# Five constant tables issued from GpSimd's queue in place of SyncE's, in a hybrid retention and sliding-window layer

## The chip, the cores and the metric

One Trainium2 chip; the kernel runs on all 8 of its cores. Each core computes 128 of the 1024 tokens, with no exchange between the cores. The metric is the time of one execution on the device in microseconds (us), which is that of the slowest core. Before the change it is 250.15 us, the median of 3 runs (249.69 to 250.16).

## The reference

One encoder layer over 1024 tokens of width 1024, all in float32. Cut to what matters:

```python
def hybrid_token_mixer(x, pos, w_in, w_out, sinks):
    rq, rk, rv, rg, aq, ak, av = jnp.split(x @ w_in, IN_SPLITS, axis=-1)
    y_ret = retention(rq, rk, rv, rg, pos)          # rotary, intra-chunk scores * decay,
                                                    # recurrent state over chunks, RMS norm, silu gate
    y_att = sliding_window_sink_attention(aq, ak, av, sinks, pos)   # partial rotary, softmax with sinks
    return jnp.concatenate([y_ret, y_att], axis=-1) @ w_out

mix = hybrid_token_mixer(h, positions, w_in, w_out, attn_sinks)
h = layer_norm(ALPHA * h + mix, ln1_g, ln1_b)
h = layer_norm(ALPHA * h + conv_ffn(h, w_up, conv_w, conv_b, w_down), ln2_g, ln2_b)
h = h + sigmoid(h @ w_ple_gate) * (p @ w_ple_proj)
```

The positions enter as angles (position times an inverse frequency), whose sine and cosine rotate queries and keys. The decays of the retention depend on the distance of two tokens.

## The kernel before

Each engine's program is written out by hand, with semaphores between them; no scheduler moves anything. Buffers are fixed places in the on-chip memory: 14 slots of 128 x 2048 float32 (1 MB each) through which the weights and earlier tokens pass as "units", in the order of a table.

**The lead stage.** The first product, over 8 slices k = 0 to 7 of the model width, computes four things of a window of 256 tokens: the retention keys (line 420, weights `rk`), the attention keys (line 425) and the attention values (line 429, both from weights `akv`). Its three operands `rk`, `akv` and the window of tokens `xw` are 1 MB each and come in 5 pieces, cut at k = 0, 1, 2, 4, 6, 8. Pieces 0 and 1 hold one slice (128 KB, rows of 1 KB), pieces 2, 3 and 4 hold two (256 KB, rows of 2 KB). TensorE waits for a piece of `rk` and `xw` ahead of line 420 of slice 0, 1, 2, 4 or 6, and for the piece of `akv` ahead of line 425 of the same slice. A name such as akv3 below is piece 3, which holds slices 4 and 5.

Two queues bring the pieces. SyncE (SP, lines 344 and 346) issues rk0, rk1, akv1, rk2, then the positions `posi` and the angle constants `cst_a` (lines 348, 349), rk3, akv3, rk4. ScalarE (ACT, lines 808 and 810) issues xw0, akv0, xw1, xw2, akv2, xw3, xw4, akv4. Behind its pieces SP goes on alone with whole units (line 341), 1 MB each with rows of 8 KB: `rq`, the first part of `cst_b` (query and key decays, line 351), `aq0`, `aq1`, `rg0`, `rg1`, then `small` (line 354: masks, sinks, norm gains) and the rest of `cst_b` (line 355: identity and decay table), `rv0`, `rv1`, and the earlier tokens.

**Behind it.** Line 387 projects the five units rq, aq0, aq1, rg0, rg1, 32 matmuls each. Line 393 is the values, 459 the attention scores, 380 to 382 the products over the earlier tokens, each from three float32r parts. VectorE turns positions and constants into sine and cosine (lines 1019 to 1052), rotates (from line 1063), and waits for `small` ahead of the softmax. The identity in `cst_b` serves the transposes, first in the middle of the earlier tokens' products. The output product is line 613, the feed-forward line 679.

GpSimd (POOL) has little to do: 7 fills (line 1429), then it waits for the rest of `cst_b` (line 1432), makes two small copies and, near the end, one reciprocal root.

Of the kernel before, what the change touches and what calls it, by code (L numbers as in the profile page):

```python
# [53 lines left out]
B_IDENT = B_KDEC_PRE + PRE_T * RET_HEADS  # L54
B_DECAY = B_IDENT + P
B_DECAY_H = B_DECAY + RET_HEADS * P
B_END = B_DECAY_H + RET_HEADS * HALO
# [40 lines left out]
def build(nc, lead, xw, x_units, w_units, cst_a_in, cst_q_in, cst_b_in, small_in, pos_in, conv_in, ln2, pT_in, out):  # L98
# [3 lines left out]
    with ctx:  # L102
# [15 lines left out]
        def sem(name):  # L118
            return ctx.enter_context(nc.semaphore(name))
# [7 lines left out]
        cst_a, cst_b = sb("cst_a", [A_END]), sb("cst_b", [B_END])  # L127
        small = sb("small", [S_END])
# [24 lines left out]
        posi, pos = sb("posi", [WIN + PRE_T], mybir.dt.int32), sb("pos", [WIN + PRE_T])  # L153
# [84 lines left out]
        def before(u):  # L238

            return next((v for v in reversed(UNITS[:UNITS.index(u)]) if SLOT[v] == SLOT[u]), None)  # L240
# [5 lines left out]
        def unit(u, shape, buffer=slots):  # L246
# [7 lines left out]
        cst_a_s, cst_q_s, cst_b_s, pos_s, small_s, conv_s, pT_s, gains_s = (  # L254
            sem(n) for n in ("cst_a", "cst_q", "cst_b", "pos", "small", "conv", "pT", "gains"))
# [77 lines left out]
        @block.sync  # L333
        def _(sp):
            def load(u):
                if before(u):

                    sp.wait_ge(*last_use(before(u)))
                src = x_units[PREVIOUS.index(u)] if u in PREVIOUS else w_units[SHARED.index(u)]
                size = UNIT // 2 if u == "x3" else UNIT  # L340
                sp.dma_start(slots[SLOT[u]][:, 0:size], src[:, 0:size]).then_inc(unit_in[SLOT[u]], 16)

            for j in range(len(LEAD_CUTS) - 1):
                sp.dma_start(lead_tile("rk", j), lead_part("rk", j)).then_inc(lead_in["rk"][j], 16)
                if j % 2:
                    sp.dma_start(lead_tile("akv", j), lead_part("akv", j)).then_inc(lead_in["akv"][j], 16)
                if j == 2:
                    sp.dma_start(posi[:, :], pos_in).then_inc(pos_s, 16)
                    sp.dma_start(cst_a[:, :], cst_a_in).then_inc(cst_a_s, 16)
            load("rq")  # L350
            sp.dma_start(cst_b[:, 0:B_IDENT], cst_q_in).then_inc(cst_q_s, 16)
            for u in ("aq0", "aq1", "rg0", "rg1"):
                load(u)
            sp.dma_start(small[:, :], small_in).then_inc(small_s, 16)
            sp.dma_start(cst_b[:, B_IDENT:B_END], cst_b_in).then_inc(cst_b_s, 16)
            for u in UNITS[UNITS.index("rv0"):UNITS.index("kx")]:
                if u not in OTHERS:
                    load(u)
            sp.dma_start(pT[:, :, :], pT_in).then_inc(pT_s, 16)
            sp.dma_start(conv[:, :, :], conv_in).then_inc(conv_s, 16)  # L360
            for u in UNITS[UNITS.index("out3"):]:
                load(u)
            sp.wait_ge(l_var, 1)
            sp.wait_ge(l_h, Z_LAST.start)
            sp.wait_ge(l_h_last, 1)
            sp.dma_start(ple_w[:, :], w_units[SHARED.index("ple")]).then_inc(ple_s, 16)
            sp.wait_ge(o_done, 3)
            sp.dma_start(gains[:, :, :], ln2).then_inc(gains_s, 16)
            for n, cols in enumerate(PIECES):
                sp.wait_ge(gt_add, n + 1)  # L370
                sp.dma_start(out[:, cols], o[:, cols]).then_inc(out_s, 16)
            sp.wait_ge(out_s, 16 * len(PIECES))
# [1049 lines left out]
        @block.gpsimd  # L1422
        def _(pool):
            G = nc.gpsimd
            fills = [(ones_rms[:, :], 1.0 / RET_V), (akT[:, :, :], 0.0), (rqT[:, :, :, :], 0.0),
                     (ones_ln[:, :], 1.0 / MODEL), (minus_half[:, :], -0.5),
                     (eps_rms[:, :], RMS_EPS), (eps_ln[:, :], LN_EPS)]
            for dst, value in fills:
                G.memset(dst, value).then_inc(filled, 1)
            pool.wait_ge(filled, FILLS)  # L1430
            pool.wait_ge(cst_b_s, 16)
            G.tensor_scalar(alpha_ident[:, :], ident, ALPHA, None, ALU.mult).then_inc(alpha_s, 1)
            pool.wait_ge(alpha_s, 1)


            def split_lo(dst, src, hi):

                return G.tensor_tensor(dst, src, hi.bitcast(fp32), ALU.subtract)

            def unit_lo(u, hi):  # L1440
                return split_lo(parts[SLOT[u]][:, :], slots[SLOT[u]][:, :], hi)

            pool.wait_ge(v_s, 1)
            G.tensor_copy(v_even[0:CHUNK, :], av[0:CHUNK, 1, :]).then_inc(v_even_s, 1)
            G.tensor_copy(v_even[CHUNK:P, :], av[CHUNK:P, 0, :]).then_inc(v_even_s, 1)
            pool.wait_ge(v_even_s, 2)

            pool.wait_ge(n_var, 1)  # L1450
            G.tensor_tensor(rstd2[:, :], var2[:, :], minus_half[:, :], ALU.pow).then_inc(n_rstd, 1)
# [113 lines left out]
```

## Time and profile before

| | |
|---|---|
| median of 3 runs | 250.15 us |
| the profiled execution | 249.98 us |
| its span, first to last instruction, slowest core | 248.4 us |
| spans of the 8 cores | 247.0 to 248.4 us |
| TensorE (PE) busy | 241.3 us, 97% of the span |
| VectorE (DVE) busy | 174.8 us, 70% |
| ScalarE (ACT) busy | 107.7 us, 43% |
| GpSimd (POOL) busy | 3.5 us, 1% |
| moved by the DMA engines | 64.52 MB, 260 GB/s in the mean |

The profile is of core 1, the slowest, unless a row names another core. Times count from the start of the span. The chain of waits follows the work that ended last back from the last instruction; a row gives the start, the length and what it was, and "issue" or "SPq L344" is the time in which a queue issued. In the list of transfers, the last number of a row is the median time from issue to landing. A DMA issue counts from the start of the issuing instruction.

### The profile page before, as it was taken

How to read it: one execution, taken by the hardware profiler on the slowest of the kernel's cores; microseconds unless marked ns; L12 is line 12 of the kernel's file. 1: busy time of each engine (PE TensorE's matmuls, PEld its weight loads, DVE VectorE, ACT ScalarE, POOL GpSimd, SP SyncE). 2: the span in 40 equal slices, each digit the busy share in tenths (PEclk: the TensorE clock that was granted, in tenths of full speed). 3: DMA queues.
4: the chain of work that ended last, by engine and by line, in shares of the span. 5: the costliest groups of instructions: out<-in, count | busy, mean ns of one | idle time of the engine just before them, and what ended most of it. 6: DMA issues, size and time to landing. Idle time of an engine off the chain costs nothing.

```text
span 248.4 us, 5441 instructions; the slowest of 8 cores (247.0 to 248.4 us)
## 1 busy us (share of the span) xinstructions
PE 241.3 (97%) x1868; PEld 226.2 (91%) x1868; DVE 174.8 (70%) x373; ACT 107.7 (43%) x220; POOL 3.5 (1%) x15
## 2 busy tenths in 40 slices
PE   7799999999999999999999999999999999999995
PEld 7589999789989999999999999999999999997784
DVE  0078986787799778175788677777777787777723
ACT  0222313798441119503664554465456454461251
POOL 2000020000000000000000000000000000000000
PEclk9999999999999999999999999999999999999999
DMA  5999999992369999999268899999999999960002
GB/s 124 284 355 339 334 369 335 321 331 87 75 198 257 306 299 335 351 339 330 100 248 270 255 315 324 344 302 317 314 311 303 334 327 295 350 219 3 1 0 84
DMA packets 12218, 64.52 MB, mean 260 GB/s; under 512 B 1696, under 2 KB 3360, under 8 KB 5024
## 3 DMA queue, kind: packets, MB, share of 16 engines
q1 hardware_dynamic: 10656, 62.08, 76.5%
q10 hardware_dynamic: 1536, 2.10, 2.7%
q8 instruction: 15, 0.25, 0.4%
q14 instruction: 11, 0.09, 0.2%
HBM read 63.25 MB, written 0.52 MB: 257 GB/s over the span
## 4 chain that ended last, share of the span: by engine, by line
PE 82%; DMA 7%; DVE 6%; SPq 2%; issue 1%; ACT 1%; DVEq 0%; ACTq 0%
PE bank L679 30%; PE bank L387 7%; PE bank L613 6%; PE bank L688 4%; DMA slot<-lead 4%; PE bank L697 4%; PE bank L690 4%; PE bank L380 4%; DMA slot<-w_units 3%; PE bank L382 3%; PE bank L381 3%; PE bank L393 3%; DVE slot L1235 2%; PE bank L759 1%; PE bank L760 1%; PE bank L766 1%
## 5 line engine op out<-in xcount | busy, mean ns | idle before, releaser
L679 PEld LDWEIGHTS bank<-hT,slot 128*128 128x128 f32 x672 | 78.4, 190 | 2.1 <-issue 0.4
L679 PE MATMUL bank<-hT,slot 128*128 128x130 f32 x672 | 78.7, 275 | 0.2 <-ACT hT L944 0.2
L1346 DVE SCALAR_TENSOR_TENSOR conv_ab<-bank,conv,conv_ab 128x128 f32<-128x128 f32 x84 | 29.4, 349 | 17.1 <-ACT conv_ab L964 12.7
L1011 DVE TENSOR_TENSOR down_lo<-slot,down_hi 128x1024 fp32r<-128x1024 f32 x22 | 26.8, 1216 | 0.1
L964 ACT ACTIVATE conv_ab<-bank,conv 128x128 f32<-128x128 f32 x42 | 19.1, 456 | 14.7 <-PE bank L679 14.4
L801 ACT ACTIVATE down_hi<-slot 128x1024 fp32r<-128x1024 f32 x22 | 23.1, 1049 | 3.9 <-DMA slot<-w_units 3.9
L801 ACT ACTIVATE part<-slot 128x512 fp32r<-128x512 f32 (+3 forms) x21 | 17.7, 845 | 8.5 <-DMA slot<-lead 8.5
L976 ACT ACTIVATE conv_ab<-conv_ab 128x128 f32<-128x128 f32 x22 | 6.9, 312 | 31.5 <-DVE conv_ab L1346 31.5
L1011 DVE TENSOR_TENSOR part<-slot,part 128x512 fp32r<-128x512 f32 (+3 forms) x21 | 20.1, 964 | 0.0
L688 PE MATMUL bank<-down_hi,g_hi 128*128 128x512 f32 x44 | 19.1, 435 | 0.0
L387 PE MATMUL bank<-slot,slot 128*128 128x130 f32 x160 | 18.0, 275 | 0.0
L387 PEld LDWEIGHTS bank<-slot,slot 128*128 128x128 f32 x160 | 17.9, 191 | 0.0
L690 PE MATMUL bank<-down_lo,g_hi 128*128 128x512 f32 x44 | 17.2, 391 | 0.0
L613 PE MATMUL bank<-mixT,slot 128*128 128x130 f32 x128 | 15.0, 275 | 0.3 <-DVE slot L1235 0.3
L613 PEld LDWEIGHTS bank<-mixT,slot 128*128 128x128 f32 x128 | 14.7, 191 | 0.6 <-issue 0.5
L697 PE MATMUL bank<-down_hi,g_lo 128*128 128x512 f32 x44 | 14.1, 397 | 0.0
L380 PE MATMUL bank<-k_hi,part 128*128 128x256 f32 x48 | 13.6, 283 | 0.0
L381 PE MATMUL bank<-k_lo,part 128*128 128x256 f32 x48 | 13.6, 283 | 0.0
L382 PE MATMUL bank<-k_hi,part 128*128 128x256 f32 x48 | 13.5, 281 | 0.0
L382 PE MATMUL bank<-part,part 128*128 128x256 f32 x48 | 13.5, 281 | 0.0
L1222 DVE TENSOR_REDUCE w_sums<-slot 128x8 f32<-128x2048 f32 x4 | 9.0, 2282 | 2.8 <-DMA slot<-w_units 2.8
L420 PE MATMUL bank<-slot,slot 128*128 128x256 f32 x32 | 8.9, 405 | 1.5 <-DMA slot<-xw 1.5
(232 smaller groups left out, 401.9 us busy)
## 6 DMA issues: line engine op xcount, KB each, us to landing
slot<-w_units SPq DMA_DIRECT2D x48, 1024.0 KB, 10.5
slot<-x_units SPq DMA_DIRECT2D x6, 1024.0 KB, 29.5
slot<-lead SPq DMA_DIRECT2D x4, 256.0 KB, 10.3
ple_w<-w_units SPq DMA_DIRECT2D x1, 1024.0 KB, 14.5
gains<-ln SPq DMA_DIRECT2D x1, 1024.0 KB, 16.5
slot<-xw ACTq DMA_DIRECT2D x3, 256.0 KB, 9.9
slot<-lead ACTq DMA_DIRECT2D x2, 256.0 KB, 9.7
slot<-x_units SPq DMA_DIRECT2D x1, 512.0 KB, 5.3
```

Of the source, the lines that this page charges most:

```text
L380: mm(dst, a_hi, b_hi, start=first, stop=False)
L381: mm(dst, a_hi, b_lo, start=False, stop=False)
L382: return mm(dst, a_lo, b_hi, start=False, stop=last)
L387: last = mm(dst, w(k), x(k), start=k == 0, stop=k == NK - 1)
L613: ins = mm(bank(OUT_BANK[n])[:, i * QW:(i + 1) * QW], w[:, k, (m % 2) * P:(m % 2 + 1) * P], mixT[:, k, :], start=first and k == heads[0] a ...
L679: last = mm(dst, w[:, part, k, :], x[:, k, :], start=k == 0, stop=k == NK - 1)
L688: mm(bank(D_BANK[half]), g_hi[:, f % 4, :], down_hi[:, f % 3, cols], start=False, stop=False, skip_group_check=True)
L690: mm(bank(D_BANK[half]), g_hi[:, f % 4, :], down_lo[:, f % 3, cols], start=False, stop=False, skip_group_check=True)
L697: return mm(bank(D_BANK[half]), g_lo[:, f % 4, :], down_hi[:, f % 3, cols], start=False, stop=f == NF - 1, skip_group_check=True)
L801: return A(dst, src, ACT.Copy)
L1011: return V.tensor_tensor(dst, src, hi.bitcast(fp32), ALU.subtract)
L1346: last = V.scalar_tensor_tensor(out=c, in0=u, scalar=par[:, 2 - back:3 - back], in1=c, op0=ALU.mult, op1=ALU.add)
```

## The change

SyncE loses five transfers, and GpSimd issues the same five, behind its fills and ahead of its first wait. Source, destination and semaphore of each stay as they are.

```diff
@@ sync engine @@
                 if j % 2:
                     sp.dma_start(lead_tile("akv", j), lead_part("akv", j)).then_inc(lead_in["akv"][j], 16)
-                if j == 2:
-                    sp.dma_start(posi[:, :], pos_in).then_inc(pos_s, 16)
-                    sp.dma_start(cst_a[:, :], cst_a_in).then_inc(cst_a_s, 16)
             load("rq")
-            sp.dma_start(cst_b[:, 0:B_IDENT], cst_q_in).then_inc(cst_q_s, 16)
             for u in ("aq0", "aq1", "rg0", "rg1"):
                 load(u)
-            sp.dma_start(small[:, :], small_in).then_inc(small_s, 16)
-            sp.dma_start(cst_b[:, B_IDENT:B_END], cst_b_in).then_inc(cst_b_s, 16)
@@ gpsimd @@
             for dst, value in fills:
                 G.memset(dst, value).then_inc(filled, 1)
+            pool.dma_start(posi[:, :], pos_in).then_inc(pos_s, 16)
+            pool.dma_start(cst_a[:, :], cst_a_in).then_inc(cst_a_s, 16)
+            pool.dma_start(cst_b[:, 0:B_IDENT], cst_q_in).then_inc(cst_q_s, 16)
+            pool.dma_start(small[:, :], small_in).then_inc(small_s, 16)
+            pool.dma_start(cst_b[:, B_IDENT:B_END], cst_b_in).then_inc(cst_b_s, 16)
             pool.wait_ge(filled, FILLS)
             pool.wait_ge(cst_b_s, 16)
```

SP's order at the start of the program, before against after (slot_51 is `rk`, slot_43 `akv`, slot_44 `rq`, slots 45 to 48 `aq0` to `rg1`):

```order
 L344 DMA slot_51<-lead 128x256 x2
 L346 DMA slot_43<-lead 128x256
-L344 DMA slot_51<-lead 128x512
-L348 DMA posi<-pos_in 128x262
-L349 DMA cst_a<-cst_a_in 128x34
-L344 DMA slot_51<-lead 128x512
+L344 DMA slot_51<-lead 128x512 x2
 L346 DMA slot_43<-lead 128x512
 L344 DMA slot_51<-lead 128x512
 L341 DMA slot_44<-w_units 128x2048
-L351 DMA cst_b<-cst_q_in 128x288
 L341 DMA slot_45<-w_units 128x2048
```

rk3, akv3, rk4 and the unit rq each stand two places further ahead in SP's queue, and aq0 three.

GpSimd's order in the changed kernel, from its fourth fill to its first instruction that waits:

```order
L1423 MEMSET ones_ln 128x128
L1423 MEMSET minus_half 128x1
L1423 MEMSET eps_rms 128x1
L1423 MEMSET eps_ln 128x1
L1424 DMA posi<-pos_in 128x262
L1425 DMA cst_a<-cst_a_in 128x34
L1426 DMA cst_b<-cst_q_in 128x288
L1427 DMA small<-small_in 128x24
L1428 DMA cst_b<-cst_b_in 128x648
L1431 TENSOR_SCALAR alpha_ident<-cst_b 128x128 [waits filled,cst_b]
```

The five transfers come right behind the fills, with no wait ahead of them. The orders of TensorE, VectorE and ScalarE are the same as before.

## Rows read from the trace of the kernel before

**Rows 1.** Spans and granted clock by core: the slowest and the fastest core.
```profile
core 1: 248.4 us, clock 1.000
core 4: 247.0 us, clock 0.998
```

**Rows 2.** Chain of waits, core 1, 0 to 24 us: start, length, what.
```profile
3.37 0.43 SPq L349
...
3.84 1.65 SPq L344
...
5.53 10.23 DMA slot<-lead
...
15.90 0.67 PE bank L425 x2
...
22.24 1.79 PE bank L387 x16
```

**Rows 3.** Chain of waits, core 1, 75 to 121 us.
```profile
80.11 8.22 DMA slot<-w_units
...
98.11 2.92 PE bank L613 x24
```

**Rows 4.** Transfers in the lead stage: size, us to landing (posi, cst_a, akv2, rk3).
```profile
posi<-pos_in SPq DMA_DIRECT2D x1, 131.0 KB, 8.2
cst_a<-cst_a_in SPq DMA_DIRECT2D x1, 17.0 KB, 9.7
slot<-lead ACTq DMA_DIRECT2D x1, 256.0 KB, 8.8
slot<-lead SPq DMA_DIRECT2D x1, 256.0 KB, 10.6
```

**Rows 5.** The same, later: akv4, akv3, rq, aq0, by their issues.
```profile
slot<-lead ACTq DMA_DIRECT2D x1, 256.0 KB, 10.5
slot<-lead SPq DMA_DIRECT2D x1, 256.0 KB, 10.2
slot<-w_units SPq DMA_DIRECT2D x1, 1024.0 KB, 12.6
slot<-w_units SPq DMA_DIRECT2D x1, 1024.0 KB, 15.7
```

**Rows 6.** Transfers of the whole span, the list by size.
```profile
cst_b<-cst_b_in SPq DMA_DIRECT2D x1, 324.0 KB, 22.8
...
swapped<-rk_raw ACTq DMA_DIRECT2D x4, 64.0 KB, 7.4
...
cst_b<-cst_q_in SPq DMA_DIRECT2D x1, 144.0 KB, 12.3
```

**Rows 7.** Timeline of TensorE, core 1: slice 2's line 425, behind akv2.
```profile
11.92 0.67 PE L425 MATMUL bank<-slot,slot 128*128 128x256 f32 x2
```

**Rows 8.** Timeline of TensorE, core 0: the first matmuls of line 387.
```profile
21.48 2.73 PE L387 MATMUL bank<-slot,slot 128*128 128x130 f32 x23
```

**Rows 9.** Windows of 2 us, core 1: last DMA share of the time and GB/s.
```profile
4.00:6.00 2.00, 2.00 (x9) 1.82 (x9) 0.00 (x0) 0.00 (x0) 0.00 (x0) 1.00 0.74 110
...
12.00:14.00 2.00, 2.00 (x12) 1.82 (x13) 0.75 (x3) 0.00 (x0) 0.00 (x0) 1.00 1.03 351
```

**Rows 10.** Timeline, core 1: start, length, engine, line, tiles.
```profile
2.35 0.10 POOL L1429 MEMSET eps_ln<- 128x1 f32 x1
...
5.66 0.98 ACTq L810 DMA_DIRECT2D slot<-lead  x1
...
7.12 0.62 SPq L341 DMA_DIRECT2D slot<-w_units  x1
...
13.14 0.30 DVE L1019 CAST pos<-posi 128x262 f32<-128x262 int32 x1 [13.14 <-DMA cst_a<-cst_a_in]
```

**Rows 11.** Timeline, core 1, 28 to 80 us: rotated queries ready, scores begin.
```profile
36.60 0.49 DVE L1093 TENSOR_TENSOR aqT<-by_cos,by_sin 128x128 f32<-128x128 f32 x2
...
43.40 1.92 PE L459 MATMUL bank<-akT,aqT 128*128 128x128 f32 x12
```

## The prediction

> **What bounds the kernel now.** I read the cores first: 247.0 to 248.4 us, the clock at full speed [rows 1]. Core 1 is the slowest, so its chain of waits comes next. It begins in the queues: SP issues lead pieces, `posi` and `cst_a` (two issues, 0.43 us each and 0.04 between), then stands 1.65 us in the issue of rk3, and akv3, issued at 5.53, lands 10.23 us later [rows 2]. From 15.90, where line 425 of slice 4 begins behind akv3, TensorE runs without a gap, and the projections of line 387 follow at 22.24 [rows 2]. Later the chain leaves TensorE once: at 80.11 a slot that its own matmuls have freed is refilled, and VectorE's sums bring it back at 98.11 [rows 3]. The refill waits for TensorE, so a later lead stage moves it too. Whatever shifts the start of line 387 shifts the end by as much. The other cores say the same: core 0 begins line 387 at 21.48 [rows 8], core 1 at 22.08 (the chain's 22.24 is where it takes over from the slice before), and core 1 ends last. So the question is when the lead pieces land once there are three queues.
>
> **How two queues share now.** Landing is issue plus time. `posi`, issued at 2.90, lands at 11.1, `cst_a`, issued at 3.37, at 13.1 [rows 2, 4]: 17 KB take 2.0 us behind 131 KB. akv2 on ACT's queue lands at 11.7 or 11.8 (TensorE takes it at 11.92 [rows 7]), akv3 at 15.8, akv4, issued at 5.66, at 16.2 [rows 5, 10]. Count the places: `posi` is SP's fifth transfer and akv2 ACT's fifth, akv3 SP's eighth and akv4 ACT's eighth. Each pair lands within 0.6 us of the other, though the pairs differ much in bytes. Every transfer has 128 rows, so I read it as turns: the engines alternate between the queues row by row, whatever a row's length. `cst_a` costs SP's queue a turn as long as that of a 256 KB piece. Small transfers on ACT's queue beside SP's rows of 8 KB bear this out: 64 KB took 7.4 us each [rows 6]. Bytes set the pace: with pair 5 1667 KB have landed, with pair 8 2964 KB, so 1297 KB in 4.5 us, 288 KB per us; rq, at 7.12 plus 12.6 = 19.7 [rows 5, 10], closes 4244 KB, 366 KB per us from there.
>
> The Trainium skill, DMA: Bandwidth & Descriptors, section Queues, rings and completion order, has it as a rule: each engine goes round the queues that have work, packet by packet. By that rule, the trace agrees (11.1 beside 11.7, 15.8 beside 16.2).
>
> **The change, part by part.**
>
> *Issues off SP.* Ahead of rk3 fall two issues, 2 x 0.47 = 0.94 us. That is the most that it can give, and only as far as issuing, not moving, is the limit. The 1.65 us in rk3's issue says that the queue was full, so I take 0 for the sum and keep 0.94 as a bound. Three more issues go behind rk4, where SP is far ahead of the landings (15.7 us for aq0 [rows 5]): nothing.
>
> *SP's places move up.* rk3 becomes fifth and akv3 sixth. These gates get looser: TensorE will not wait for them. But ACT's places do not move, and now longer rows stand beside them: rk3's 256 KB beside akv2 in place of `posi`'s 131 KB, and, last, rq beside akv4 in place of akv3.
>
> *GpSimd's queue.* Its last fill starts at 2.35 [rows 10], so its first transfer goes out near 2.5. The trace has no DMA issue of GpSimd. Its nearest rows are SP's, 0.43 unhindered and 1.65 held up [rows 2]: all five are out between 4.6 and 10.7 us. That is inside the lead stage either way. A page's price: the Trainium skill, DMA: Bandwidth & Descriptors, section Latency and other measured facts, gives about 1 us to the first byte for this path against 0.6; by it the sum would not move. The five carry 131 + 17 + 144 + 12 + 324 = 628 KB [rows 4, 6] (the 12 from the order, 128x24). Before, 148 KB of them were ahead of the last lead piece, so 480 KB are new there.
>
> *Gate 1, akv2.* With all three queues in step, its fifth turn closes 256 x 3 + 512 x 2 + 131 + 17 + 144 = 2084 KB instead of 1667: 417 / 288 = 1.4 us later, 13.2. With only `posi` and `cst_a` served by then 273 KB, 0.9 us; with none of GpSimd's 125 KB, 0.4 us. From this gate to line 387 there are 9.9 us of work with no wait: 0.67 [rows 2] + 0.44 here, five slices of 1.75 each (15.90 to 22.24 is 3.6 slices). Without a later gate line 387 would start between 12.3 + 9.9 = 22.2 and 13.3 + 9.9 = 23.2; I take 22.8. Against 22.2: +0.6, bounds 0 to +1.0.
>
> *Gate 2, akv4.* TensorE wants it for line 425 of slice 6, 7.2 us behind gate 1: at 20.1. It now stands turn by turn beside rq, whose rows are 8 KB. rq closes 3072 + 628 + 1024 = 4724 KB, 480 more than before: 480 / 366 = 1.3 us later, 21.0. akv4 lands one or two rows ahead of it in step, so 20.5 to 21.0; out of step, behind GpSimd's bytes alone, 16.2 + 480 / 288 = 17.9, and it costs nothing. I take 20.5, since places 5 and 8 kept step before. With 0.14 to take it up, 1.1 for the rest of slice 6 and 1.75 for slice 7, line 387 starts at 23.5: +1.3 in all (not on top of gate 1). With 21.0 it is +1.8.
>
> *What hides the rest.* VectorE starts the angles at 13.14 behind `cst_a` [rows 10]; they now come some 2 us earlier. That gives nothing: its rotated queries are ready at 37.1, TensorE wants them at 43.40 [rows 11], and these 6.3 us are also what covers late positions. The rest of `cst_b`, issued behind rg1, took 22.8 us [rows 6] with its first need in the middle of the earlier tokens' products; it only comes earlier, and the small table with it. aq0 landed at 24.3 (an issue at 8.6 plus 15.7 [rows 5]) for a need at 22.2 + 3.6 = 25.8. It now has 336 KB more ahead of it, 0.9 us, and its need moves by 1.3: hidden; should TensorE not move, 0.6 us of cover are left. From rv0 on, the bytes ahead are what they were.
>
> Sum: 249.98 + 1.3 = 251.3 for the profiled execution, which stands 0.17 under the median; **251.4 us** against 250.15. This case's own range is 250.6 (gate 1 alone) to 252.2.
>
> **The rivals.**
>
> *A. The saved issues show.* From 4 to 6 us the engines moved only 110 GB/s at 0.74 of their time, against 351 at 12 to 14 [rows 9]: GpSimd's bytes could fall into that hole and cost the pieces nothing. Then akv3 comes up to 0.94 us sooner, and the limit is akv2 as it stands: 11.92 + 9.9 = 21.8, or -0.5 us. 249.7 us. For it: akv3's gate is on core 1's chain, with two of the removed issues in it. Against: akv2 has SP's longer rows beside it even then, and 480 KB are more than the hole. The Trainium skill, in its front page (Trainium Kernel Development and Optimization, section Key Constraints), says that several issuing engines save only the sequencer's issue time; by that rule alone this rival is all that there is, to be had in part.
>
> *B. Nothing.* ACT's queue runs ahead of rq instead of in step, so gate 2 is idle, and the hole takes most of GpSimd's bytes, so gate 1 moves by the 0.4 us of rk3's rows: 22.2 again, 250.2 us. Against: both pairs that could be read kept step.
>
> *C. Late tables.* GpSimd's issues, or its queue beside 8 KB rows (7.4 us for 64 KB [rows 6]), bring `posi` and `cst_a` so late that the angles bind. It decides where they land past 13.1 + 6.3 = 19.4 us; from there each us costs one. At 22 us it is 2.6, so 252.8. Against: the first two are issued by 6 us in the dearest reading, ahead of any 8 KB row.
>
> **How the numbers follow.** Forecast 0.62, A 0.15, B 0.18, C 0.05. A measurement of this kernel tells about 0.2%, 0.5 us, from no change. A alone is faster, 0.15. B and a sliver of the forecast are the same, 0.2. The rest, 0.65, is slower. The range takes B in, reaches to A's middle at 249.7, and up to 252.5, past the forecast's upper bound, with part of C.
>
> **What would show it.** Right: line 425 of slice 2 starts about 1 us later than 11.92; slice 4 begins with no wait; akv4 lands past 19, near rq, and slice 6 waits for it; line 387 starts near 23.5 on most cores; `cst_a` lands ahead of 13.1. Wrong in gate 2: akv4 lands before 19 and slice 6 doesn't wait. Wrong altogether: akv2 no later than 11.8 and line 387 at 22.2 or sooner. Something else again would be a wait of VectorE for `cst_a` past 19 us, or a gap of TensorE between 24 and 80 us.

## The result, and the profile after

The changed kernel takes 254.69 us, median of 4 runs (253.38 to 255.09), against 250.16 us (249.69 to 250.83) of the kernel before on the same chip. The ratio is 1.0179, 95% interval 1.0156 to 1.0202: slower by 4.5 us, where 1.3 us were forecast. The sign was right. The time lies outside the range of the prediction. In some executions of any of these kernels the cores of one die show a granted clock of 0.82 to 0.89 and the time is 271 to 288 us; medians, ratios and intervals leave these out, and one of e1 at 257.48 us.

The profiled run took 255.09 us. Its list of spans and granted clock by core, in full:

```profile
core 0: 251.6 us, clock 0.993
core 1: 252.3 us, clock 0.986
core 2: 252.1 us, clock 0.985
core 3: 251.4 us, clock 0.993
core 4: 253.5 us, clock 0.985
core 5: 251.6 us, clock 0.991
core 6: 252.3 us, clock 0.993
core 7: 250.8 us, clock 1.000
```

All cores are longer than before, by 3.5 to 6.5 us, and seven of eight no longer have TensorE's full clock in the mean [rows 1]. The slowest is core 4, and its chain of waits (start, length, what; line numbers are 6 lower than before) has the place:

```profile
2.95 11.63 DMA slot<-lead
14.71 1.19 PE bank L419 x2
15.90 0.86 PE bank L423 x4
16.76 1.71 PE bank L414 x4
...
24.08 0.87 PE bank L414 x4
...
27.56 17.87 PE bank L381 x160
...
85.40 8.28 DMA slot<-w_units
...
103.47 2.92 PE bank L607 x24
```

Two things stand here. The chain comes out of the lead piece akv2, which ends TensorE's wait at 14.71. And the four matmuls of line 414 take 1.71 us at 16.76 and 0.87 at 24.08: the same work, twice as long. Beside core 1 of the kernel before, the second product phase at line 607 begins at 103.47 for 98.11 [rows 3], 5.4 later, and the projections (line 381, before 387) at 27.56 for 22.24 [rows 2], 5.3 later. Core 4 itself began its projections at 21.19 before:

```profile
21.19 3.07 PE L387 MATMUL bank<-slot,slot 128*128 128x130 f32 x26
```

It begins them at 27.40 now, 6.2 later, and its span is 6.5 longer (253.5 for 247.0 [rows 1]). Nearly all of the loss is made ahead of the projections. The timeline of TensorE on core 4 shows it piece by piece; what stands in brackets is the idle time ahead and what ended it:

```profile
11.10 1.10 PE L414 MATMUL bank<-slot,slot 128*128 128x256 f32 x4 [1.04 <-DMA slot<-xw]
14.71 1.19 PE L419 MATMUL bank<-slot,slot 128*128 128x256 f32 x2 [2.51 <-DMA slot<-lead]
15.70 1.06 PE L423 MATMUL bank<-slot,slot 128*128 128x128 f32 x4
...
27.40 2.85 PE L381 MATMUL bank<-slot,slot 128*128 128x130 f32 x24
```

The same stretch in windows of 2 us (the seventh number after the bounds, ahead of the DMA share, is the granted clock):

```profile
10.00:12.00 2.00, 0.96 (x5) 0.68 (x4) 0.18 (x1) 0.00 (x0) 0.00 (x0) 1.00 1.02 275
12.00:14.00 2.00, 0.20 (x1) 0.00 (x0) 1.67 (x6) 0.00 (x0) 0.00 (x0) 1.00 0.98 255
14.00:16.00 2.00, 1.29 (x4) 1.14 (x5) 1.68 (x4) 0.00 (x0) 0.00 (x0) 0.52 1.03 341
16.00:18.00 2.00, 2.00 (x8) 1.73 (x8) 1.78 (x3) 0.00 (x0) 1.17 (x1) 0.50 0.98 362
18.00:20.00 2.00, 2.00 (x9) 1.73 (x8) 1.79 (x3) 1.17 (x1) 0.04 (x1) 0.50 1.02 375
20.00:22.00 2.00, 2.00 (x10) 1.72 (x10) 1.79 (x3) 0.74 (x1) 0.00 (x0) 0.77 0.97 327
22.00:24.00 2.00, 2.00 (x15) 1.84 (x14) 1.68 (x3) 0.00 (x0) 0.00 (x0) 1.00 1.05 342
```

TensorE is idle through nearly all of 12 to 14, and from 14 to 21 it has a clock of 0.50: 1.2 GHz, the lower of its two levels. Eight matmuls fall into 16 to 18 us, 15 into 22 to 24. The other six cores that lost clock show 0.50 in like windows, for 3.4 or 6.8 us each (2 us times what a window lacks of 1.00, doubled, summed). The DMA engines meanwhile move 255 GB/s from 12 to 14, against 351 on core 1 before [rows 9].

The transfers, by their issues (size, us to landing; akv2, then rq and akv4):

```profile
slot<-lead ACTq DMA_DIRECT2D x1, 256.0 KB, 11.6
...
slot<-w_units SPq DMA_DIRECT2D x1, 1024.0 KB, 17.8
slot<-lead ACTq DMA_DIRECT2D x1, 256.0 KB, 18.2
```

akv2, issued at 2.95, took 11.6 us for 8.8 [rows 4]. akv4 took 18.2 for 10.5 and rq 17.8 for 12.6 [rows 5]: they land at 23.5 and 22.8, side by side. GpSimd's queue, from the timeline of core 4, with VectorE's first use:

```profile
2.39 0.75 POOL L1424 DMA_DIRECT2D posi<-pos_in  x1
3.13 0.55 POOL L1425 DMA_DIRECT2D cst_a<-cst_a_in  x1
...
4.72 0.56 POOL L1428 DMA_DIRECT2D cst_b<-cst_b_in  x1
...
11.82 0.30 DVE L1013 CAST pos<-posi 128x262 f32<-128x262 int32 x1 [11.82 <-DMA cst_a<-cst_a_in]
```

All five are out by 5.3 us, at about 0.55 us each behind a first of 0.75, and the angles begin 1.3 us earlier than before [rows 10], which gives nothing, as predicted.

The one core that kept its clock, core 7, shows the kernel without that loss. In its timeline TensorE waits three times after 13 us:

```profile
13.51 0.67 PE L419 MATMUL bank<-slot,slot 128*128 128x256 f32 x2 [1.80 <-DMA slot<-lead]
...
17.10 1.10 PE L414 MATMUL bank<-slot,slot 128*128 128x256 f32 x4 [0.73 <-DMA slot<-xw]
...
22.44 0.67 PE L419 MATMUL bank<-slot,slot 128*128 128x256 f32 x2 [0.76 <-DMA slot<-lead]
...
25.13 2.06 PE L381 MATMUL bank<-slot,slot 128*128 128x130 f32 x17
```

These are akv2, the window piece xw3, and akv4. Of the cores whose clock fell only 3 and 6 still wait for akv4 (0.45 and 0.78 us): on the others TensorE comes to slice 6 later than akv4. So three things were at work: a late akv2 (gate 1 of the prediction), a late akv4 (gate 2), and the clock. The experiments take them apart.

### The profile page after: what moved, and what is told of

Read it like the earlier page. It is cut to its first block, busy times and chain, and to the rows that moved or that the text cites. A ratio compares the mean times of both kernels' runs of the same rounds, so it can differ in the third digit from the quotient of the medians.

```text
span 253.5 us, 5441 instructions; the slowest of 8 cores (250.8 to 253.5 us)
## 1 busy us (share of the span) xinstructions
PE 244.4 (96%) x1868; PEld 229.2 (90%) x1868; DVE 174.7 (69%) x373; ACT 107.4 (42%) x220; POOL 7.5 (3%) x20
## 4 chain that ended last, share of the span: by engine, by line
PE 83%; DMA 8%; DVE 6%; issue 1%; ACTq 1%; ACT 1%; DVEq 0%; SPq 0%
PE bank L673 30%; PE bank L381 7%; PE bank L607 6%; DMA slot<-lead 5%; PE bank L691 4%; PE bank L682 4%; PE bank L684 4%; PE bank L374 3%; DMA slot<-w_units 3%; PE bank L376 3%; PE bank L375 3%; PE bank L387 3%; PE bank L414 2%; DVE slot L1229 2%; PE bank L419 1%; PE bank L423 1%
## 5 line engine op out<-in xcount | busy, mean ns | idle before, releaser
L1340 DVE SCALAR_TENSOR_TENSOR conv_ab<-bank,conv,conv_ab 128x128 f32<-128x128 f32 x84 | 29.3, 348 | 16.9 <-ACT conv_ab L958 12.5
L958 ACT ACTIVATE conv_ab<-bank,conv 128x128 f32<-128x128 f32 x42 | 19.1, 454 | 15.9 <-PE bank L673 15.7
L682 PE MATMUL bank<-down_hi,g_hi 128*128 128x512 f32 x44 | 19.2, 437 | 0.0
L607 PEld LDWEIGHTS bank<-mixT,slot 128*128 128x128 f32 x128 | 14.7, 191 | 0.6 <-issue 0.6
L375 PE MATMUL bank<-k_lo,part 128*128 128x256 f32 x48 | 13.6, 283 | 0.0
L374 PE MATMUL bank<-k_hi,part 128*128 128x256 f32 x48 | 13.6, 283 | 0.0
L376 PE MATMUL bank<-k_hi,part 128*128 128x256 f32 x48 | 13.5, 281 | 0.0
L376 PE MATMUL bank<-part,part 128*128 128x256 f32 x48 | 13.5, 281 | 0.0
L414 PE MATMUL bank<-slot,slot 128*128 128x256 f32 x32 | 10.6, 465 | 1.1 <-DMA slot<-xw 1.0
## 6 DMA issues: line engine op xcount, KB each, us to landing
slot<-lead SPq DMA_DIRECT2D x4, 256.0 KB, 12.6
slot<-xw ACTq DMA_DIRECT2D x3, 256.0 KB, 13.9
```

The source lines that it names most:

```text
L374: mm(dst, a_hi, b_hi, start=first, stop=False)
L375: mm(dst, a_hi, b_lo, start=False, stop=False)
L376: return mm(dst, a_lo, b_hi, start=False, stop=last)
L607: ins = mm(bank(OUT_BANK[n])[:, i * QW:(i + 1) * QW], w[:, k, (m % 2) * P:(m % 2 + 1) * P], mixT[:, k, :], start=first and k == heads[0] a ...
L682: mm(bank(D_BANK[half]), g_hi[:, f % 4, :], down_hi[:, f % 3, cols], start=False, stop=False, skip_group_check=True)
L1340: last = V.scalar_tensor_tensor(out=c, in0=u, scalar=par[:, 2 - back:3 - back], in1=c, op0=ALU.mult, op1=ALU.add)
```

## The experiments

In what follows, landings are medians over the 8 cores of a kernel's profiled run. They are steadier than one core's. The table gathers those that the arguments need. "New KB" counts by places, as the prediction does: the transfers that land whole ahead of akv2 and did not before. "Moved" is what all queues together had moved when akv2 landed, counted from the packets (KB of 1024 bytes). The last column is how much more that is than the 2047 KB before, divided by akv2's delay; where the delay is under 1 us it is loose.

| kernel | new KB | akv2 | akv3 | akv4 | moved | KB per us |
|---|---|---|---|---|---|---|
| before | | 11.1 | 15.2 | 15.6 | 2047 | |
| after | 429, and a part of 324 | 14.0 | 16.5 | 22.5 | 2818 | 261 |
| e1_fill | as after | 13.3 | 16.3 | 22.6 | 2662 | 270 |
| e2_two_on_pool | 273 | 12.5 | 13.9 | 19.3 | 2488 | 300 |
| e3_three_on_pool | 156, and a part of 324 | 13.6 | 17.3 | 17.8 | 2750 | 280 |
| e4_sp_behind_lead | 125 | 11.8 | 12.8 | 16.4 | 2304 | 338 |
| f1_one_piece | 144 | 11.8 | 16.0 | 16.2 | 2258 | 304 |
| f2_six_pieces | 96, and a part of 48 | 11.6 | 15.7 | 16.4 | 2149 | 198 |
| h4_324_on_pool | 324 | 12.6 | 16.8 | 17.0 | 2497 | 300 |
| i2_324_on_act | 341 | 13.2 | 15.7 | 19.2 | 2690 | 301 |
| g1_akv4_on_sp | as after | 14.2 | 16.2 | 18.8 | 2876 | 269 |
| g2_akv4_fill | as after | 13.8 | 15.8 | 18.4 | 2758 | 259 |
| h2_behind_akv2 | 125 | 11.8 | 12.8 | 15.3 | 2448 | 525 |
| h3_light_partner | none | 11.0 | 14.0 | 17.1 | 2011 | |
| i1_light_mended | none | 10.9 | 13.9 | 16.3 | 1938 | |

(After: rk3 in `posi`'s place is 125 KB more; `posi`, `cst_a` and the query and key decays are 292, `small` is 12; the rest of `cst_b` lands at 16.1. In e3 it lands at 14.1, in h4 at 11.2. In f2 three to five of the six pieces have landed, four in the median.)

### The clock

**e1_fill.** The changed kernel, with eight matmuls that nobody reads in TensorE's wait for akv2.

```diff
+                if k == 2:
+                    for _ in range(8):
+                        mm(bank(6)[:, 0:P], ones_rms[:, :], ones_rms[:, :], start=True, stop=True)
                 lead_piece("akv", k)
```

> The changed kernel with 8 extra matmuls of 128x128 on a bank that is not in use, ahead of TensorE's wait for akv2. They only fill the 2 to 3 us of that wait. Theory: the changed kernel pays three things, the later akv2 (14.7 instead of 11.2 to 11.9 us), the clock at half for 4 to 7 us after the idle stretch, and the later akv4 (23.4 us). The fill removes the second alone. The granted clock stays at 1.00 on all cores, the L414 groups behind akv2 take 0.87 instead of 1.71 us, and akv4 then binds at slice 6: line 381 starts at about 26, 250 + 3.3 = 253.3 to 254.0 us. Rival, that the clock is all of the excess over the forecast: 251.5 us. Rival, that the clock does not matter: unchanged, 254.7.

Measured: ratio 1.017 (1.0122 to 1.0217), profiled run 253.54 us, spans 249.8 to 251.9. The profiled run has a clock of 0.999 or more on every core (another, of 254.79 us, has 0.987 and 0.992 on two), and yet nothing that can be told from the change itself was won. A wait on core 0 says why:

```profile
23.20 0.67 PE L422 MATMUL bank<-slot,slot 128*128 128x256 f32 x2 [1.80 <-DMA slot<-lead]
```

With a full clock TensorE reaches slice 6 sooner and waits there for akv4, on all eight cores (0.3 to 2.2 us). The loss of clock and gate 2 lie over each other. The expected range, 253.3 to 254.0, has the profiled run in it; the ratio stands for 254.3.

**g1_akv4_on_sp.** The changed kernel with akv4 issued by SP ahead of rq (and no longer by ACT).

```diff
-                if j % 2:
+                if j in (1, 3, 4):
                     sp.dma_start(lead_tile("akv", j), ...
-                if j % 2 == 0:
+                if j in (0, 2):
                     act.dma_start(lead_tile("akv", j), ...
```

> The changed kernel with akv4 issued by SP behind rk4, ahead of rq, and no longer by ACT. Theory of turns: akv4 stands beside no row of 8 KB, lands at 19 to 20 instead of 22 to 23.5 us, and slice 6 waits on no core. Gate 1 (akv2 at 13.5 to 14.7) stays as it is, and so does the clock that falls behind it on some cores. Cores at full clock start line 381 at 23.5 to 24.5 instead of 25.1 to 26 and end near 249.5 to 250.5; cores whose clock falls keep their 25.5 to 27. As the slowest of eight cores sets the time, it falls by 1 us or less: 253.5 to 254.7. Rival, that gate 2 is a matter of bytes: akv4 lands when it did, nothing changes on any core.

Measured: 254.28 us, ratio 1.017 (1.0137 to 1.0203). akv4 comes at 18.8, a little ahead of the 19 to 20 expected, and slice 6 waits on no core; the clock is 0.986 to 0.993 on six cores; line 381 begins between 23.0, on a core with full clock, and 26.8. The time is as expected.

**g2_akv4_fill.** Both edits together.

> Both repairs at once: akv4 issued by SP ahead of rq, and the 8 filling matmuls ahead of the wait for akv2. What is left of the change is gate 1 alone, akv2 at 13.3 to 14.7. Theory: no core's clock falls, slice 6 does not wait, line 381 starts at 23.2 to 24.6, spans 249.2 to 250.6, time 251.5 to 252.3 us. If it stays above 253, something else than the three parts costs.

Measured: 251.90 us, ratio 1.0079 (1.005 to 1.0108). In the profiled run line 381 begins at 23.05 to 24.20 on the eight cores, and no clock is below 0.998. As expected. The fillers do not hold the clock every time, but nearly: over five executions 2 of 40 clocks are below 0.995 (both 0.993), in g1, without them, 23 of 32.

By the middle of the ratios either repair alone gives back 0.2 us (e1's interval, 1.0122 to 1.0217, leaves room for 1.4), both together 2.5 us (1.0179 less 1.0079; with both intervals 1.6 to 3.4). What is left, 2.0 us (1.2 to 2.7), is gate 1. Core 4 of the changed kernel gives the same sums: 14.71 + 9.9 = 24.6 by gate 1, 23.5 + 0.14 + 1.1 + 1.75 = 26.5 by gate 2, and 27.4 measured. The clock costs 2.8 us beyond gate 1, but only 0.9 beyond gate 2.

### Which part of the change

**e2_two_on_pool.** The kernel before, with `posi` and `cst_a` alone on GpSimd. **e3_three_on_pool.** With the other three alone on GpSimd. The edit of e2:

```diff
-                if j == 2:
-                    sp.dma_start(posi[:, :], pos_in).then_inc(pos_s, 16)
-                    sp.dma_start(cst_a[:, :], cst_a_in).then_inc(cst_a_s, 16)
+            pool.dma_start(posi[:, :], pos_in).then_inc(pos_s, 16)
+            pool.dma_start(cst_a[:, :], cst_a_in).then_inc(cst_a_s, 16)
```

> The kernel before with only posi and cst_a issued by GpSimd; the other three stay in SP's queue. Theory of turns: rk3 stands beside akv2, two of GpSimd's turns are ahead of it: akv2 lands near 13, and rq stands beside akv4, which lands past 21 and holds slice 6. Line 387 starts at 24 to 25: 252.5 to 253.5 us. Rival, bytes alone: no byte is new ahead of the lead pieces, so 250.2 or a little less.

> The kernel before with posi and cst_a in their old places on SP, and the decays, the small table and the rest of cst_b issued by GpSimd. Theory of turns: all of the 480 KB are new ahead of the lead pieces, but the pairs stay as they were, akv4 beside akv3: only akv2 is later, 12.7 to 13.7 us, and slice 6 does not wait. Line 387 starts near 23 to 23.5: 251.0 to 252.0 us, with the clock falling on few cores or none. Rival, bytes alone: the whole of the change's cost is in these 480 KB, 254 us.

e2 measured 252.76 us, ratio 1.0104 (1.0062 to 1.0145). The time is in the expected range, but not by the expected path: akv4, now beside rq, lands with it (19.3 and 19.1), not past 21, and slice 6 waits on no core. TensorE is hardly there sooner, as gate 1 and seven us of work end at 19.3 to 21.6, and line 387 begins at 21.8 to 24.0 where 24 to 25 were expected. In the sum this was gate 1, with a core at a clock of 0.986 to 0.993 the slowest in three of four runs. e3 measured a ratio of 1.0248 (1.0203 to 1.0292), its profiled run 254.74 us, where 251 to 252 were expected: a miss. The time fits its rival better, that these 480 KB are the whole of the change's cost; gate 2 is not in it, as akv4 lands at 17.8 and slice 6 waits on one core only, 0.70 us. Its spans and clocks by core show where:

```profile
core 0: 253.2 us, clock 0.985
core 1: 249.9 us, clock 1.000
...
core 4: 249.0 us, clock 1.000
```

Core 4 is 2 us longer than before [rows 1]. Core 0 is 4 us behind it. Its windows:

```profile
12.00:14.00 2.00, 0.00 (x0) 0.00 (x0) 0.00 (x0) 0.00 (x0) 0.00 (x0) 0.82 0.83 262
14.00:16.00 2.00, 0.41 (x1) 0.44 (x2) 0.05 (x1) 0.00 (x0) 0.18 (x1) 0.50 1.02 354
16.00:18.00 2.00, 2.00 (x8) 1.73 (x8) 1.68 (x6) 0.00 (x0) 0.40 (x1) 0.50 1.07 408
```

It waited 4.15 us for akv2, to 15.59 (cores 1 to 7 began between 13.5 and 14.1), and then worked at half clock. The time is that of the slowest of eight cores, so one core whose piece comes late and whose clock falls behind that wait sets it. A sum with the median landing misses this. The length of the wait alone does not tell whose clock falls: in this run core 1 waited 2.62 us and kept 1.000, core 7 waited 1.70 and had 0.993.

### SyncE's places without a third queue

**e4_sp_behind_lead.** No GpSimd: `posi` and `cst_a` are issued by SP right behind rk4.

```diff
-                if j == 2:
-                    sp.dma_start(posi[:, :], pos_in).then_inc(pos_s, 16)
-                    sp.dma_start(cst_a[:, :], cst_a_in).then_inc(cst_a_s, 16)
+            sp.dma_start(posi[:, :], pos_in).then_inc(pos_s, 16)
+            sp.dma_start(cst_a[:, :], cst_a_in).then_inc(cst_a_s, 16)
             load("rq")
```

> The kernel before with nothing on GpSimd; posi and cst_a go to SP behind all lead pieces, ahead of rq. Theory of turns: rk3 beside akv2 makes it 0.4 us later (12.1), posi and not rq stands beside akv4, akv3 and rk3 come 1.5 to 2 us earlier, so slice 4 does not wait. Line 387 starts at 21.7 to 22.2, and the angles start near 18, within the 6.3 us that cover them: 249.8 to 250.5 us, the same. Rival, that SP's saved issues ahead of rk3 count: 249.2 to 249.7. Rival, that taking posi out of its place is what costs: 251 or more.

Measured: 249.81 us, ratio 1.0003 (0.9981 to 1.0025): the same, as forecast. rk3 is issued 0.95 us sooner and akv3 gains 2.4 us; akv2, with longer rows beside it, loses 0.8, and line 387 starts where it did (21.6 for 21.5, medians). So the two issues taken off SP bring no time; what they would be worth with akv2 where it was is not told apart.

**h1_three_late.** e4, and the other three on GpSimd behind a wait for akv4.

```diff
+            pool.wait_ge(lead_in["akv"][4], 16)
+            pool.dma_start(cst_b[:, 0:B_IDENT], cst_q_in).then_inc(cst_q_s, 16)
+            pool.dma_start(small[:, :], small_in).then_inc(small_s, 16)
+            pool.dma_start(cst_b[:, B_IDENT:B_END], cst_b_in).then_inc(cst_b_s, 16)
```

> The kernel with posi and cst_a on SP behind the lead pieces (e4), and the other three tables issued by GpSimd behind a wait for akv4, when the lead stage is over. Theory: a third queue costs only while lead pieces are under way, so this is e4 again, 249.6 to 250.3 us, the same as before. Rival, that GpSimd's path costs in itself: 251 or more.

Measured: 250.15 us, ratio 1.0004 (0.9989 to 1.0018). These three tables on GpSimd's queue cost nothing once the lead stage is over. The harm of the change is in when the bytes come.

### The price of a byte ahead of akv2

**f1_one_piece**, **f2_six_pieces**, **h4_324_on_pool.** The kernel before, with one table alone on GpSimd: the 144 KB of query and key decays in one transfer, the same in six of 48 columns, and the 324 KB of the rest of `cst_b`. The edit of f2 (VectorE waits for all six):

```diff
-            sp.dma_start(cst_b[:, 0:B_IDENT], cst_q_in).then_inc(cst_q_s, 16)
+            for n in range(6):
+                cols = slice(n * B_IDENT // 6, (n + 1) * B_IDENT // 6)
+                pool.dma_start(cst_b[:, cols], cst_q_in[:, cols]).then_inc(cst_q_s, 16)
```

> The kernel before, with the 144 KB of decays (cst_q) alone on GpSimd's queue, in one transfer with rows of 1152 bytes. One turn of a third queue and 144 KB new ahead of akv2: by bytes 0.5 us, by turns about 0.5 to 0.8. The median of akv2's landings over the 8 cores goes from 11.3 to about 11.9.

> The same 144 KB on GpSimd's queue in six transfers, rows of 192 bytes. Theory, that the third queue costs by its turns and short rows beside its bytes: akv2 lands 1.5 us or more later than in the kernel with one piece, 13.2 to 14.5. Rival, that only bytes count: the same 11.9 as with one piece.

> The kernel before with the 324 KB of the rest of cst_b alone on GpSimd's queue, one transfer, rows of 2592 bytes. In the prediction a new byte ahead of akv2 cost 1 us per 288 KB; the runs so far say 1 us per 180 KB. akv2's median landing, 10.9 before, is then 12.0 by the first and 12.6 to 12.7 by the second, and the bytes moved from 10 to 14 us fall from 321 GB/s toward 275 by the second.

akv2 came at 11.8, 11.6 and 12.6 (11.1 before); the times were 250.84, 250.47 and 251.35 us, one run each, the first two within the spread of the kernel before beside them (249.66 to 251.18). In f2 four whole transfers of GpSimd, 96 KB, stood ahead of akv2 and cost 0.5 us, in f1 one of 144 KB cost 0.7. Priced by the transfer that is 0.13 and 0.7; and f2 is nowhere near the 13.2 to 14.5 that a price by turns gave it. So what GpSimd's queue takes from the others goes by bytes, not by its count of transfers. h4, 1.5 us later, lies between the two prices that were tried, and so does its rate from 10 to 14 us, 299 GB/s for the expected 321 or 275.

**i2_324_on_act.** The same 324 KB, issued by ACT right ahead of akv2, to see whether the price is that of GpSimd's queue.

```diff
+                if j == 2:
+                    act.dma_start(cst_b[:, B_IDENT:B_END], cst_b_in).then_inc(cst_b_s, 16)
                 if j % 2 == 0:
                     act.dma_start(lead_tile("akv", j), ...
```

> The kernel before with one edit: the rest of cst_b, 324 KB, is issued by ACT right ahead of akv2 instead of by SP behind rg1. akv2 is then ACT's sixth transfer, beside SP's sixth, cst_a. It tells what 324 KB ahead of akv2 cost on a queue that an engine with hardware-fed descriptors already uses, against 1.5 us (12.4 against 10.9, medians of 8 cores) for the same bytes on GpSimd's queue. With cst_a's 17 KB it is 341 KB more. If bytes cost the same wherever they are queued and the high price was of the stretch (180 to 215 KB per us), akv2 lands 1.6 to 1.9 later, at 12.5 to 12.8. If the price of 288 KB per us holds for bytes on the old queues and the third queue is dearer, it lands at 12.0 to 12.2. Line 425 of slice 2 waits accordingly; the time is 251.0 to 252.0 us.

akv2 at 13.2, 2.1 us late, above the range of either reading. The time was 253.01 us, also above the range, with a clock of 0.991 to 0.993 on six cores; TensorE had waited 1.6 to 2.9 us at slice 2. So the high price is not GpSimd's: counted by places the new bytes cost 1 us per 160 KB here (341 in 2.1 us), and 216 on GpSimd (h4). akv2's new place in ACT's queue, the sixth beside `cst_a`, is part of it. In bytes moved (the table) the price is the same for both, 301 and 300 KB per us: 643 KB more here, 451 in h4.

The moved bytes, as means over the 8 cores of the GB/s column of the windows:

| us | 4 to 6 | 6 to 8 | 8 to 10 | 10 to 12 | 12 to 14 | 14 to 16 |
|---|---|---|---|---|---|---|
| before | 135 | 244 | 279 | 292 | 350 | 366 |
| after | 151 | 236 | 285 | 262 | 287 | 353 |
| i2_324_on_act | 153 | 232 | 298 | 258 | 329 | 373 |

The slow stretch at 4 to 6 is hardly filled by the new bytes (151 for 135), with any of the queues. At 11.07 us, when akv2 lands in the kernel before, the changed kernel has moved just as much (2049 KB for 2040, medians). The new bytes stood in place of others till then; what akv2 lacked was moved afterwards, at 262 to 287 GB/s. That is 256 to 280 KB per us, 3 to 11% below the prediction's 288. So the price of a byte was nearly right, and it was the count of bytes that was short. The queues on core 4, by packets and MB, from 0 to the landing of akv2, before (11.04 us):

```profile
q1 hardware_dynamic: 925, 0.93, 36.9%
q10 hardware_dynamic: 858, 1.18, 36.6%
```

and after (14.57 us):

```profile
q1 hardware_dynamic: 889, 1.25, 30.7%
q10 hardware_dynamic: 847, 1.16, 28.6%
q0 software_dynamic: 233, 0.63, 17.9%
```

q1 is SP's queue, q10 ACT's, q0 GpSimd's. In the medians over the cores 771 KB more have been moved, 552 by GpSimd's queue and 265 by SP's, and 51 fewer by ACT's, where the prediction's count of places gave 417. By places 304 KB of GpSimd's land ahead of akv2; the other 248 are of the last table, still under way. On SP's queue part of akv3 has gone too. A transfer lands with its last packet, and by then the queues have moved much of what stands behind it. That holds before the change as well (2047 KB moved, 1667 by places).

With the tables on GpSimd and on ACT alike the rate at 10 to 12 falls below 292 (262 and 258). Why, stays open.

### Repairs

**h2_behind_akv2.** g1, and GpSimd waits for akv2 ahead of its five transfers.

```diff
+            pool.wait_ge(lead_in["akv"][2], 16)
             pool.dma_start(posi[:, :], pos_in).then_inc(pos_s, 16)
```

> The change mended by two edits: GpSimd issues its five transfers behind a wait for akv2, and akv4 is issued by SP ahead of rq. SP has the weights alone. Theory: akv2 lands as in e4 (11.7 median, not 13.9), the clock falls on almost no core, akv3 lands near 14.5 to 15.5 and akv4 near 18, neither holds TensorE by more than a few tenths; cst_a lands at 15 to 17, inside the cover. Line 381 starts at 21.7 to 22.6, 250.2 to 251.0 us against 254.5. Rival, that bytes cost wherever they stand in the stage: 252 or more.

Measured: 254.73 us, ratio 1.0187 (1.0162 to 1.0212), a clear miss. The lead stage is mended (line 381 begins at 20.5 to 22.2), but on core 0 VectorE gets `cst_a` only at 20.90, issued at 13.16 beside SP's 8 KB rows, and the waits of TensorE list two new ones (total us, times, longest):

```profile
PE bank L374 <- DVE part L1005: 2.1, 1, 2.1
PE bank L453 <- DVE aqT L1087: 2.0, 1, 2.0
```

This is the prediction's rival C, late tables, made here by my own repair. The two waits are 4.1 us of the 5.5 by which core 0 is longer (253.0 for 247.5). The rest is the clock again, behind the second of them, which ends at 55.19:

```profile
56.00:58.00 2.00, 2.00 (x11) 2.00 (x11) 1.79 (x4) 2.00 (x8) 0.00 (x0) 0.50 0.49 184
```

Four of the eight cores show such a stretch of 3.4 us between 46 and 60 us.

**h3_light_partner.** The kernel before; akv2 on SP, where its place has `cst_a`'s 17 KB beside it on ACT, and `posi` last on ACT.

```diff
-                if j % 2:
+                if j in (1, 2, 3):
                     sp.dma_start(lead_tile("akv", j), ...
-                if j == 2:
-                    sp.dma_start(posi[:, :], pos_in).then_inc(pos_s, 16)
-                    sp.dma_start(cst_a[:, :], cst_a_in).then_inc(cst_a_s, 16)
@@ scalar engine @@
-                if j % 2 == 0:
+                if j in (0, 4):
                     act.dma_start(lead_tile("akv", j), ...
+                if j == 2:
+                    act.dma_start(cst_a[:, :], cst_a_in).then_inc(cst_a_s, 16)
+            act.dma_start(posi[:, :], pos_in).then_inc(pos_s, 16)
```

> A use of the turns, all on the two hardware queues: SP issues rk0, rk1, akv1, rk2, akv2, rk3, akv3, rk4; ACT issues xw0, akv0, xw1, xw2, cst_a, xw3, xw4, akv4, posi. akv2 now stands beside the 17 KB of cst_a in place of the 131 KB of posi, and every later piece is up to one place further ahead. Theory: akv2 lands at 10.3 to 10.7 (median 10.9 before), akv3 at about 13.9 (15.2), line 387 starts at 20.6 to 21.2 on the median core (21.5), the angles start near 17 under cover: 249.2 to 249.8 us, faster than before by 0.2 to 0.4%. Rival, that order within the stage doesn't matter: 250.1.

Measured: ratio 1.0131 (1.0099 to 1.0163), a miss again, for the same reason: akv2 and akv3 land at 11.0 and 14.0, about as meant, but `posi`, ACT's last transfer beside rq, lands at 19.6. On core 0:

```profile
19.75 0.30 DVE L1019 CAST pos<-posi 128x262 f32<-128x262 int32 x1 [19.75 <-DMA posi<-pos_in]
...
43.96 2.00 PE L456 MATMUL bank<-akT,aqT 128*128 128x128 f32 x12 [1.75 <-DVE aqT L1093]
...
54.05 0.35 PE L377 MATMUL bank<-part,x_hi 128*128 128x256 f32 x1 [2.05 <-DVE part L1011]
```

Core 0 kept its clock (250.3 us). Cores 1, 3 and 4 did not, again at 55 to 60 us, and core 4 is the slowest with 253.3.

**i1_light_mended.** The same with akv4 on SP too, so that `posi` stands beside rk4, a lead piece.

```diff
-                if j in (1, 2, 3):
+                if j >= 1:
                     sp.dma_start(lead_tile("akv", j), ...
-                if j in (0, 4):
+                if j == 0:
                     act.dma_start(lead_tile("akv", j), ...
```

> The kernel before with akv1 to akv4 all on SP (SP's order: rk0 rk1 akv1 rk2 akv2 rk3 akv3 rk4 akv4, then rq), and on ACT xw0 akv0 xw1 xw2 cst_a xw3 xw4 and last posi. It is the run with the light partner, mended in the one place where that run failed: posi is now ACT's eighth transfer and stands beside a lead piece (rk4), not beside rq's rows of 8 KB. If the theory of pairs by number is right, akv2 lands near 10.9 (median of the 8 cores), akv3 near 14.0 and posi near 15.5, well ahead of the 19.4 past which late angles bind; VectorE waits for posi to 15 or 16, TensorE has no wait behind the lead stage at the lines of the scores and of the earlier tokens' products, line 387 starts at 20.6 to 21.6, and the time is 249.2 to 250.0 us, ratio 0.996 to 1.000. If the waits of that run came from akv2 and cst_a having changed places rather than from posi's landing, the time stays at 251 to 253.5. Rival of no gain: akv4, now SP's ninth and behind everything, lands past 17 and gives the gain of akv2 back: 250.0 to 250.5.

Measured: 249.52 us against 250.08, ratio 0.9978 (0.996 to 0.9997), over 12 runs. `posi` lands at 15.7 and akv4 at 16.3, and the projections start at 20.3 to 21.3. This is the only version that measured faster than both kernels, if only by 0.2%, with an interval that just leaves out no change. The lead stage gains 0.8 us (projections at 20.7 for 21.5, medians), of which some 0.55 arrive. On core 3, the slowest, `posi` is taken at 16.53 and the products over the earlier tokens already wait:

```profile
PE bank L417 <- DMA slot<-xw: 2.3, 1, 2.3
...
PE bank L377 <- DVE part L1011: 0.5, 1, 0.5
```

## Why the prediction came out short

*What bounds the kernel, and no change behind the lead stage.* Right. On core 4 the start of the projections moved by 6.2 us and the span by 6.5.

*Issues off SP, 0.* Right: e4, which takes the two issues from ahead of rk3, is the same as before to 0.2%. Rival A fell with the result, and so did B.

*Places in step.* Right for SP and ACT in the main: transfers of the same place land within 1.2 us of each other in every kernel (rk3 and akv2: e4 11.4 and 11.8, e2 12.3 and 12.5; rq and akv4: after 21.6 and 22.5, e2 19.1 and 19.3), but for three, ACT's last one or two beside SP's rk4, just ahead of rq, where ACT's is 1.7 to 2.0 later (xw4 in e2, akv4 in h3 and i2). GpSimd's queue doesn't step with them: in the changed kernel its second, third and fourth transfers land at 11.5, 12.7 and 13.8, all between the fourth and the fifth of ACT.

*Gate 1, line 387 at 22.8 by it, +0.6.* That new bytes make akv2 late was right, that three queues keep step was not, and the size was wrong. The bounds had TensorE take akv2 at 12.3 to 13.3; it took it at 13.5 to 14.7, median landing 14.0. The term that failed is the count of bytes ahead of akv2, 417 KB at the most. It goes by whole transfers in step, with 292 KB of GpSimd's. The runs showed 771 KB, 552 of them GpSimd's, whose queue does not keep step. The price of 288 KB per us measured 261: 771 / 288 is 2.7 us, 771 / 261 the 2.95 by which akv2 was late. So of the 1.5 us that are missing even from the upper bound of 1.4 the count makes 1.2 and the price 0.3. Gate 1 alone is +2.0 us (g2), with neither the clock nor gate 2.

*Gate 2, akv4 at 20.5 and line 387 at 23.5.* The mechanism was right and its place too. The size was not: akv4's median landing is 22.5, 6.9 later than before. 480 KB more at 366 KB per us were to make rq 1.3 later. It is 2.4 later (21.6 for 19.1), with 778 KB more moved when it lands, at 324 KB per us: the same short count. And akv4 lands 0.9 behind rq, not ahead. On core 4 line 387 would be at 26.5 by it, for 23.5.

*"Slice 4 begins with no wait".* Right on core 4, wrong on core 7: xw3 on ACT's queue came 0.73 us late.

*The clock.* This step was missing. The sum took each us of waiting as one us, and the matmuls behind it at full speed. It put this term at nothing and gave no reason. Here 1.8 to 3.5 us of idle TensorE at slice 2 went with a stretch at 1.2 GHz on seven of eight cores, and fillers in that idle time kept the full clock on all eight in the profiled runs of e1 and g2. By g1 and g2, which differ in the fillers alone, it is worth 0.9% (1.017 less 1.0079), 2.3 us (with both intervals 1.2 to 3.4), where gate 2 doesn't hide it. It is also why the slowest core matters so much (e3). Gate 1, gate 2 and the clock do not add: gate 1 is 2.0 us, and of the other 2.5 either of the two alone makes nearly all. The Trainium skill, TensorE: Matmul & The Clock Gate, section Part 1: The HAM clock gate, has the rule that the array's default state is the throttled one and activity lifts it; the windows above (0.20 us busy from 12 to 14, then a clock of 0.52 and 0.50) and e1's profiled run (eight matmuls in that hole, then 1.00) agree with it.

*What hides the rest.* That the tables come earlier and give nothing is right. But the cover was read at one place, the scores. There it was right: h3 took `posi` at 19.75, 0.94 ahead of its projections; the prediction's limit, 19.4 with projections at 22.08, is 2.7 ahead; the difference is 1.75, and 1.75 was the wait. The products over the earlier tokens wait for VectorE as well (line 380 of before), and their cover is shorter: adding h3's waits, h2's and i1's on core 3 (3.8, 4.1 and 0.5 us) to how far `posi` or `cst_a` came ahead of the projections (0.9, 0.7 and 4.6) gives 4.7, 4.8 and 5.1. So late tables bind from about 17 us, not 19.4.

## What to carry to other kernels

A transfer that is moved to an idle queue is not out of the way: it delays the pieces that the next matmul waits for by its bytes. Count all that the queues will have moved when the last packet of the piece lands, with what is under way behind it, and not only the transfers that land whole ahead of it: here 771 KB for 417. Price a new wait of TensorE at more than its length, since the granted clock can fall behind it (here behind waits of 1.7 us and more, though not each time), and take the latest core, not the median. Before a table is put behind something, add up every consumer's cover, not the first one's; the order that paid gave the urgent piece the lightest partner on the other queue.

## What I had not expected of the hardware

- The DMA engines move only 135 GB/s from 4 to 6 us with several transfers waiting in each queue, and no added queue filled that hole (133 to 160 in the sixteen kernels). What limits them there stays open.
- 324 KB cost akv2 1.5 us on GpSimd's queue and, with 17 KB more, 2.1 us on ACT's. An issue on GpSimd took 0.55 us, the first 0.75.
- A small transfer that stands beside 8 KB rows is slow from whichever queue: 7.7 us for 17 KB on GpSimd's (h2, issued at 13.16, used at 20.90), 14.6 us for 131 KB at the end of ACT's (h3, core 0).
- The fall of the clock differs from core to core for like waits: in the changed kernel core 3 idled 1.84 us and had 0.993 in the mean, core 7 idled 1.80 and had 1.000; in i2 core 5 idled 2.84 us and kept 1.000.
